# Half-size products from the second gate/up tile on, with the sums made ahead of the norm

### What does this kernel compute?

```python
def rms_norm(x, g):   # x * rsqrt(mean(x^2) + eps) * g
def swiglu(h, w_gate, w_up, w_down):
    return (jax.nn.silu(h @ w_gate) * (h @ w_up)) @ w_down
x = x + 0.5 * swiglu(rms_norm(x, ffn1_norm[l]), ffn1_w_gate[l], ffn1_w_up[l], ffn1_w_down[l])
```

### Which lines change?

The pairs begin with the second tile. The first pair's weight sums and all activation sums come ahead of the norm's scale on VectorE; the low parts follow in the order of the products, and TensorE waits for each activation sum by itself. The sources of the activation sums move to another buffer. In the first stage, whose first group keeps whole products, the sums of the next group move to earlier down products.

```diff
 def fast_tiles(q, g):
-    return range(0 if g else 2, F_GROUPS[g][1]) if q or g else range(0)
+    return range(0 if g else 1, F_GROUPS[g][1]) if q or g else range(0)
...
+T_USED = (T1, T2, T3, T4)
...
-        u_half = sums.rearrange("p (k s n) -> p k s n", s=2, n=HS)
+        t_source = view(6656, KT * S)
+        u_half = t_source.rearrange("p (k s n) -> p k s n", s=2, n=HS)
...  # TensorE, one pair
-                pe.wait_ge(t_split, T_COUNT * (FAST[q] + 1))
+                t0 = T_COUNT * FAST[q]
+                pe.wait_ge(t_split, t0 + 1)
                 pe.wait_ge(s_split, m * 2 + 1)
                 product(m5, summed_w(S1), summed_u(T1)).then_inc(w_mm, 1)
+                pe.wait_ge(t_split, t0 + 2)
...
-                        for j in range(0 if q else 1, 4):
+                        for j in range(2) if q else range(1, 4):
...
-                        if g:
-                            for j in (0, 2):
-                                fast_pair(At(n + j), PAIR[n + j], q)
+                        for j in (0, 2) if g else (2,):
+                            fast_pair(At(n + j), PAIR[n + j], q)
...  # ScalarE, group 0
+                        if fast:
+                            for i in range(T_COUNT):
+                                round_summed(q, i)
+                                if i == 1:
+                                    first_sums_rounded(n + 2)
                         if q:
                             keep_rstd(q)
+                        next_weights(n + 1)
...  # VectorE
+            def sums_1_3(c):
+                a11, a12, a21, a22 = raw_halves(c)
...
+                tt(w_part[S1], a21, a22, ALU.add)
+                chain.done(v, tt(w_part[S3], a11, a21, ALU.add))
+
+            def sums_2_4(c):
+                a11, a12, a21, a22 = raw_halves(c)
+                tt(w_part[S2], w_part[S1], a11, ALU.add).then_inc(s_made, 1)
                 v.wait_ge(s_made, PAIR[c] + 1)
+                tt(w_part[S4], w_part[S2], a12, ALU.add).then_inc(s4_made, 1)
...  # VectorE, group 0
-                    if g == 0:
-                        next_low(n)
-                        if q:
-                            norm_scale(q)
-                        if fast:
-                            for j in T_ORDER:
-                                summed(q, j)
+                    if fast and g == 0:
+                        first = PAIR[n + 2]
+                        sums_1_3(n + 2)
+                        for j in T_ORDER:
+                            summed(q, j)
+                        sums_2_4(n + 2)
+                        norm_scale(q)
+                        rest_of_sums(first, 0)
+                        for i in range(2):
+                            rest_of_summed(q, i)
+                        rest_of_sums(first, 1)
                         v.wait_ge(rstd_set, q + 1)
                         gate(n, 0)
+                        rest_of_summed(q, 2)
                         up(n + 1, 0)
-                        next_low(n + 1)
-                        if fast:
-                            weight_sums(n + RING)
-                            for j in T_ORDER:
-                                rest_of_summed(q, j)
+                        rest_of_summed(q, 3)
                         rest_of_tile(0, 0)
-                        next_low(n + 2)
-                        gate(n + 2, 1)
-                        if fast:
-                            for half in range(2):
-                                rest_of_sums(PAIR[n + RING], half)
-                        else:
-                            tables()
-                        up(n + 3, 1)
-                        next_low(n + 3)
-                        rest_of_tile(1, 1)
-                        if fast:
-                            weight_sums(n + RING + 2)
+                        weight_sums(n + RING)
```

More of the change, by code:

```diff
@@ L263, in two_blocks @@
             before_t = operands.enter_context(nc.sbuf_tensor("before_t", [P, 5 * S], F32))
-            t_hi, t_lo = (operands.enter_context(nc.sbuf_tensor(n, [P, 4, KT // 2, HS], F32R)) for n in ("t_hi", "t_lo"))
+            t_hi = operands.enter_context(nc.sbuf_tensor("t_hi", [P, 4, KT // 2, HS], F32R))
+            t_lows = operands.enter_context(nc.sbuf_tensor("t_lows", [P, KT, 2, HS], F32R))
             after_t = operands.enter_context(nc.sbuf_tensor("after_t", [P, 14084 - 10752], F32))
@@ L326, in two_blocks @@
         w_sum = view(10752, 4 * HC)
-        u_half = sums.rearrange("p (k s n) -> p k s n", s=2, n=HS)
+        t_source = view(6656, KT * S)
+        u_half = t_source.rearrange("p (k s n) -> p k s n", s=2, n=HS)
         t_sum = [u_half[:, 0:4, 0, :], u_half[:, 0:4, 1, :], u_half[:, 4:8, 1, :], u_half[:, 4:8, 0, :]]
+        t_lo = [t_lows[:, 0:4, 0, :], t_lows[:, 0:4, 1, :], t_lows[:, 4:8, 1, :], t_lows[:, 4:8, 0, :]]
         t_sign = [1.0, 1.0, -1.0, 1.0]
@@ L654, in summed_u @@
                 def summed_u(j):
-                    return lambda k: (t_hi[:, j, k, :], t_lo[:, j, k, :])
+                    return lambda k: (t_hi[:, j, k, :], t_lo[j][:, k, :])
                 wait_split(pe, p)
@@ L668, in fast_pair @@
                 product(m3, summed_w(S4), plain_u(1, 1)).then_inc(w_mm, 1)
+                pe.wait_ge(t_split, t0 + 3)
                 if again:
@@ L671, in fast_pair @@
                 product(m7, summed_w(S3), summed_u(T3)).then_inc(w_mm, 1)
+                pe.wait_ge(t_split, t0 + 4)
                 wait_split(pe, p1)
@@ L1154, in step, with round_summed @@
                     round_weights(p)
-            def round_summed(q, j):
+            def round_summed(q, i):
+                j = T_USED[i]
                 act.wait_ge(t_made, T_COUNT * FAST[q] + j + 1)
@@ L1163, in source @@
                 if q in FAST:
-                    a(tile(sums, k), tile(x, k), ACT.Copy, scale=col(gain)).then_inc(t_src, 1)
+                    a(tile(t_source, k), tile(x, k), ACT.Copy, scale=col(gain)).then_inc(t_src, 1)
             def high(c):
@@ L1183, in next_weights, with sums_rounded, first_sums_rounded @@
                 negated(c)
+            def sums_rounded(m, half):
+                act.wait_ge(s4_made if half else s_made, m + 1)
+                if m:
+                    act.wait_ge(w_mm, m * 5 - 2 + 2 * half)
+                at = slice(half * CH, half * CH + CH)
+                a(sum_hi[:, at], w_sum[:, at], ACT.Copy).then_inc(s_rounded, 1)
+            def first_sums_rounded(c):
+                for half in range(2):
+                    sums_rounded(PAIR[c], half)
             def ffn(n, q, f, gain, more=True, joint=False):
@@ L1191, in high_tile @@
                     a(tile(h_hi, k), gate_t, ACT.Copy).then_inc(f_rounded, 1)
[L1193 to L1199, removed]
                 def keep(m, src):
@@ L1209, in ffn @@
                             next_weights(n)
-                        next_weights(n + 1)
+                        if fast:
[3 more added lines that the diff above has]
+                                    first_sums_rounded(n + 2)
                         if q:
                             keep_rstd(q)
+                        next_weights(n + 1)
                         act.wait_ge(taken, n + RING + 1)
                         silu()
-                        if fast:
-                            for j in T_ORDER:
-                                round_summed(q, j)
                         act.wait_ge(taken, n + 1 + RING + 1)
                         high_tile(0)
-                        next_weights(n + 2)
-                        if fast:
-                            act.wait_ge(t_split, T_COUNT * (FAST[q] + 1))
-                            for half in range(2):
[L1224 to L1239, removed]
+                        for t in () if fast else range(1, fn):
+                            c = n + 2 * t
+                            next_weights(c)
+                            act.wait_ge(taken, c + RING + 1)
+                            silu()
+                            next_weights(c + 1)
+                            act.wait_ge(taken, c + 1 + RING + 1)
+                            high_tile(t)
+                            if t == 1:
+                                act.wait_ge(par_set, 3)
                     for t in fast:
@@ L1261, in ffn @@
                         for k in range(KT):
-                            a(tile(sums, k), tile(x, k), ACT.Copy, scale=col(G_FFN1 + k)).then_inc(t_src, 1)
+                            a(tile(t_source, k), tile(x, k), ACT.Copy, scale=col(G_FFN1 + k)).then_inc(t_src, 1)
                     for k in range(KT):
@@ L1277, in ffn @@
                             source(q + 1, k, gain + k)
-                        if not (q or g) and k in (3, 4, 5, 6):
-                            round_summed(q, T_ORDER[k - 3])
+                        if not (q or g) and k in (2, 3):
+                            for i in range(2):
+                                round_summed(q, 2 * k - 4 + i)
```

(79 more changed lines are left out.)

### What did one profiled run look like?

One profiled execution on the slowest core, in us unless ns is written; L12 is line 12 of the kernel. 1 busy time (PEld: TensorE's weight loads), 2 busy tenths in 40 slices (PEclk: granted clock), 3 DMA queues, 4 the chain that ended last, 5 costly groups with the idle time before them and its releaser, 6 DMA issues.

```text
span 3403.6 us, 53424 instructions
## 1 busy us (share of the span) xinstructions
PE 3355.5 (99%) x20506; PEld 2914.4 (86%) x20506; DVE 2436.0 (72%) x3862; ACT 1688.5 (50%) x2687; POOL 711.7 (21%) x611
## 2 busy tenths in 40 slices
PE   9999999999999999999899999999999999999998
PEld 7899786879899889978687989977899898889987
DVE  5677797558677867878755867865687675567866
ACT  4455466346455645546534644544464453455543
POOL 0011194112011201119411201120220020031103
PEclk9999998999999999999999999999999999999999
DMA  5376442335676667644233657622275662228654
GB/s 162 95 183 144 110 106 60 108 88 139 151 173 149 144 151 180 139 110 106 62 112 87 143 144 171 155 86 63 75 166 146 146 165 83 63 80 187 149 143 112
DMA packets 657034, 428.40 MB, mean 126 GB/s; under 512 B 17456, under 2 KB 620488, under 8 KB 656840
## 3 DMA queue, kind: packets, MB, share of 16 engines
q1 hardware_dynamic: 617096, 317.08, 33.0%
q0 software_dynamic: 35712, 103.30, 16.7%
q10 hardware_dynamic: 4032, 5.51, 0.7%
HBM read 314.68 MB, written 2.10 MB: 93 GB/s over the span
## 4 chain that ended last, share of the span: by engine, by line
PE 92%; DVE 3%; POOL 2%; ACT 1%; issue 1%; DMA 0%; ACTq 0%; POOLq 0%; SPq 0%; DVEq 0%
PE bank L592 16%; PE bank L590 16%; PE bank L591 16%; PE bank L631 11%; PE bank L633 11%; PE bank L632 11%; PE bank L758 1%; PE bank L760 1%; PE bank L759 1%; PE bank L743 1%; POOL mem L2360 1%; PE bank L962 1%; POOL mem L2361 1%; PE bank L946 1%; PE bank L998 1%
## 5 line engine op out<-in xcount | busy, mean ns | idle before, releaser
L1171 ACT ACTIVATE w_hi<-raw 128x1024 fp32r<-128x1024 f32 (+2 forms) x403 | 365.6, 907 | 536.7 <-PE bank L592 518.4
L592 PE MATMUL bank<-h_hi,w_lo 128*128 128x512 f32 (+1 forms) x1568 | 609.2, 389 | 0.0
L590 PE MATMUL bank<-h_hi,w_hi 128*128 128x512 f32 (+1 forms) x1568 | 605.0, 386 | 0.7 <-DVE w_lo L1632 0.7
L591 PE MATMUL bank<-h_lo,w_hi 128*128 128x512 f32 (+1 forms) x1568 | 603.2, 385 | 0.0
L2405 POOL DMA_DIRECT2D w_lo<-raw x248 | 215.4, 869 | 1618.2 <-ACT w_lo L1179 1618.0
L1142 ACT ACTIVATE w_hi<-raw 128x1024 fp32r<-128x1024 f32 x199 | 209.0, 1058 | 408.7 <-PE bank L592 397.3
L590 PE MATMUL bank<-u_hi,w_hi 128*128 128x512 f32 x1008 | 403.6, 400 | 3.5 <-DVE u_lo L1636 2.0
L592 PE MATMUL bank<-u_hi,w_lo 128*128 128x512 f32 x1008 | 399.1, 396 | 0.0
L591 PE MATMUL bank<-u_lo,w_hi 128*128 128x512 f32 x1008 | 397.3, 394 | 0.0
L631 PE MATMUL bank<-t_hi,sum_hi 128*128 128x256 f32 x1368 | 379.9, 278 | 0.6 <-DVE sum_lo L1719 0.6
L632 PE MATMUL bank<-t_lo,sum_hi 128*128 128x256 f32 x1368 | 379.5, 277 | 0.0
(11 more groups left out here) (299 smaller groups left out, 7798.9 us busy)
## 6 DMA issues: line engine op xcount, KB each, us to landing
w_lo<-raw POOLq DMA_DIRECT2D x134, 512.0 KB, 6.6
raw<-in_w_in SPq DMA_DIRECT2D x96, 512.0 KB, 3.8
raw<-in_ffn_w_gate SPq DMA_DIRECT2D x88, 512.0 KB, 4.0
raw<-in_ffn_w_up SPq DMA_DIRECT2D x88, 512.0 KB, 5.2
raw<-in_ffn_w_down SPq DMA_DIRECT2D x64, 512.0 KB, 5.2
w_lo<-raw POOLq DMA_DIRECT2D x90, 256.0 KB, 4.0
raw<-in_w_gate SPq DMA_DIRECT2D x44, 512.0 KB, 4.0
raw<-in_w_up SPq DMA_DIRECT2D x44, 512.0 KB, 5.1
```

Source lines behind the costliest of these rows:

```text
L590: mm(o, w_hi[:, s, w], rhs_hi[:, r], start=k == order[0], stop=False)
L591: mm(o, w_hi[:, s, w], rhs_lo[:, r], start=False, stop=False)
L592: ins = mm(o, w_lo[:, s, w], rhs_hi[:, r], start=False, stop=k == order[-1])
L1171: ins = a(w_hi[:, to % RING, part], raw[:, to % RING, part], ACT.Copy)
```

### How long did it take before?

| what | value |
|---|---|
| median of 3 runs | 3405.09 us (3404.99 to 3406.38) |
| the profiled execution's own time, its span | 3405.49 us, 3403.6 us |
| TensorE busy | 3355.5 us (99%) |
| VectorE busy | 2436.0 us (72%) |
| ScalarE busy | 1688.5 us (50%) |
| TensorE's share of the chain that ended last | 92% |

### Faster or slower?

Change in run time: +0.75%.

The changed kernel takes 3433.03 us in the median (3426.05 to 3434.46), the kernel before 3405.20 us: 27.8 us more from median to median. The ratio of the runs is 1.0075 (95% interval 1.0066 to 1.0085). The profiled execution has a span of 3431.4 us.

What follows compares the result with a forecast made beforehand. VectorE, busy nearly without a gap, was taken to make TensorE stall 2.9 and about 2.5 us a stage against 1.4 us saved: net plus 3.5 to 4.5 us, five times, about plus 19 us. Predicted 3424 us, range 3409 to 3434.

Steps and rivals of the forecast that it cites:

- A pair in the place of a plain tile saves TensorE 1.4 us a stage: Five changed stages: second plain tile, about 11.2 us, exchanged for a pair of 9.81 us; 7 us less TensorE in all.
- A stall before the spread: Sums ahead of the norm on VectorE let the spread start at about 3056.6, TensorE there at 3053.67: 2.9 us stall.
- The idle time that the sums fill: VectorE's idle time for the statistics, until 3048.16 at a stage's start, taken as 2.29 us.
- the first weight sum: One of four weight sums put ahead of the norm on VectorE, each priced at about 0.65 us.
- A second stall of about 2.5 us at the second pair's summed products: Behind the spread VectorE is still late, so TensorE stalls once more, about 2.5 us, at these products.
- The size: Net loss of 3.5 to 4.5 us a stage, five times: about plus 19 us.
- VectorE 4.7 us later: One more loop turn (9.55 us), less filled idle time (2.29) and the second plain tile's operations with gaps (2.6).
- no slack: Before the change, the next sums' low part was done at 3077.84, its product came at about 3077.9.
- The way to a faster kernel, VectorE's sums filling idle time alone: Neither spread nor pairs wait, so the bare 7 us come off: 3398 us; faster by over 0.2% given chance 0.10.

### Why was the prediction right?

The main cause: the change takes 1.4 us from TensorE in each of five stages but adds a pair's worth of work to VectorE, which had only 1.8 to 3.1 us of idle time ahead of the norm at the start of a stage to take it in, so TensorE waits for VectorE's chain. With three quarters of the activation sums and of their low parts left out, about 6 us of VectorE's work a stage, the kernel took 3405.1 us instead of 3433.0 us: the whole loss was gone.

- **A pair in the place of a plain tile saves TensorE 1.4 us a stage.** This held: where no wait remained (the second changed stage of the kernel with most of the sums left out), the stretch from the statistics to the first down product took 75.70 us, against 77.21 us before.
- **A stall before the spread, forecast at 2.9 us a stage.** It was there in all five, 2.96 to 3.91 us, 17.2 us in all. Two terms of it were off. The idle time that the sums fill was taken from the last stage, 2.29 us; in the five stages it was 1.84 to 3.10 us. And the first weight sum was priced at 0.65 us. It took 1.78 us in three stages, where it had moved into the time in which GpSimd still adds squares, and 0.68 us in the two where GpSimd had finished. In the last stage GpSimd's last addition ran from 3066.24 for 1.62 us, VectorE's sum started at 3066.63 and ended 0.55 us after that addition, and 0.55 us after it in the other two stages as well. With the norm's scale ahead of the sums, so that the weight sum starts when GpSimd has finished, it took 0.68 to 0.69 us in all five. The Trainium skill, page "SBUF — State Buffer", section "SBUF: two separate sides", says that a VectorE operation with two SBUF inputs and a GpSimd operation that reads SBUF want the same pair of ports, that the one that starts first has it for its whole instruction and that "the other fully blocks"; both operations here read two such inputs, GpSimd's started first, and the times about agree. No run took GpSimd's addition alone away, so this cause is argued and not shown.
- **A second stall of about 2.5 us at the second pair's summed products.** The lateness was there, but only 0.6 us of it in each of two stages showed as a wait. Behind the first stall the granted clock was 0.50 for a while (1.2 instead of 2.4 GHz), so TensorE came late itself and the wait was hidden. The forecast had no such step. The Trainium skill, page "TensorE: Matmul & The Clock Gate", section "What's actually happening", says "the default state is throttled, and activity releases the throttle"; the trace agrees, 0.50 behind 3.90 us of idle time and 1.00 again after some products. Most of the lower clock was no cost of its own. With twelve extra products in the idle time the clock stayed at 1.00 in the last stage, the second pair waited 1.87 us instead, and the stretch to the first down product stayed at 82.2 us. In the first, third and fourth stages TensorE came 0.5 to 0.7 us earlier with the idle time filled: that much, 2 us in all, the lower clock did cost. The kernel with the extra products still took 3435.5 us, as in four stages its clock fell behind the new wait, where nothing hid it.
- **That it is the chain and not one stall** is shown by the third tile's first summed product, which belongs to the first pair before the change and to the second pair after it. In the last stage it started 21.14 us behind the statistics' products before the change and 25.97 us after it; 25.97 us with the spread two products later in TensorE's order (3430.3 us in all); 25.96 us with the idle time filled. In the second stage it was as steady; in the other three it came 0.5 to 0.7 us earlier in both, by what the lower clock had cost, and never earlier than VectorE was done. TensorE's order changed where it waited, not when VectorE let it go on. Putting the norm's scale ahead of the sums removed the stall at the spread, but the idle time before the statistics came back, the first pair waited 4.61 us, and the kernel took 3440.4 us.
- **The size.** Forecast were 3.5 to 4.5 us a stage, 19 us in all and 3434 us at most; measured were 27.8 us in all and 3433.0 us, close under that bound. The five stages cost 4.70 us each on average, 23.5 us together. A part of the gap is the forecast's own sum. With VectorE 4.7 us later, no slack, and TensorE held back 2.9 us and ahead by 1.4 us, the second wait comes to 3.2 us and not 2.5 us, and a stage to 4.7 us, which is what it cost. VectorE's low part for the third tile came 3.9 to 5.0 us later than before, 4.4 us on average, so 4.7 us was near; in the last stage it was so by two errors that offset each other in part, the weight sum's extra 1.1 us and a wait for ScalarE of 0.77 us that fell away. The lower clock added its 2 us.
- **What lies outside the five stages.** The other 4.3 us of the profiled execution come from three stretches between and behind the stages, which became 1.2, 1.6 and 2.0 us longer; the start, which holds the first stage, became 0.9 us shorter. They weren't traced to the change: in the five kernels that have it in some form the same three stretches differ among themselves by 3.7, 1.7 and 1.6 us. The final 27 us ran at a granted clock of 0.72, against 0.81 before. The changed kernel's own times spread over 8.4 us. The forecast had nothing for this, and that the total still lies inside its range is luck in part.
- **The way to a faster kernel, VectorE's sums filling idle time alone,** failed on the amount: there were 1.8 to 3.1 us of idle time for 7.4 us of sums.

### What carries over to other kernels?

A scheme that trades matmuls for additions is paid by the engine that adds: look at that engine's timeline where the trade is made, and not at its share of the span, which was 72% here while it was busy almost without a gap at each stage's start. A stall that can be moved (another order, filler work) without the next late event moving is not the cause; measure a fixed event behind it against a fixed one ahead, and do so in every stage: the last stage alone would have hidden what the lower clock cost in three others. Work that is moved forward into another engine's busy time has to be priced there, and not where it stood.

### What was not expected of the hardware?

A VectorE sum of 128x512 took 1.78 us beside a GpSimd addition and 0.68 to 0.69 us without one; that put 1.1 us at the head of the chain in three of the five stages. And filling TensorE's idle time kept its clock at 1.00 there without making the kernel faster: the wait moved behind it, and in four of the five stages the clock fell there instead.
